# Token squares on another engine and a new order of key and value steps in a fused attention and expert layer

**Trace summary.** One profiled execution on the slowest core, in us unless ns is written; L12 is line 12 of the kernel. 1 busy time (PEld: TensorE's weight loads), 2 busy tenths in 40 slices (PEclk: granted clock), 3 DMA queues, 4 the chain that ended last, 5 costly groups with the idle time before them and its releaser, 6 DMA issues.

```text
span 608.1 us, 5572 instructions; the slowest of 8 cores (594.3 to 608.1 us)
## 1 busy us (share of the span) xinstructions
PE 452.1 (74%) x1726; PEld 208.7 (34%) x1726; DVE 325.1 (53%) x791; ACT 218.6 (36%) x556; POOL 166.9 (27%) x168
## 2 busy tenths in 40 slices
PE   3999959988999688879576746766764865666665
PEld 2897847645766234334122201210210220000000
DVE  4757975331642656944294476357348447533442
ACT  4622243321132266573135334224233432422222
POOL 3011111111152514433334423323333232333300
PEclk9999969998688678878769765755766566555555
DMA  8979732634189999999999999999999999999994
GB/s 235 325 270 327 272 86 78 217 86 139 44 250 275 337 335 322 333 320 344 330 331 328 334 325 334 330 337 317 337 338 333 339 335 330 335 331 323 338 329 133
DMA packets 27181, 172.75 MB, mean 284 GB/s; under 512 B 3984, under 2 KB 4112, under 8 KB 9104
## 3 DMA queue, kind: packets, MB, share of 16 engines
q0 software_dynamic: 18432, 134.23, 66.8%
q1 hardware_dynamic: 8720, 38.17, 19.4%
HBM read 171.86 MB, written 0.52 MB: 283 GB/s over the span
## 4 chain that ended last, share of the span: by engine, by line
DMA 41%; PE 33%; DVE 13%; issue 6%; ACT 6%; SPq 0%; POOL 0%; POOLq 0%; DVEq 0%; ACTq 0%
DMA rows<-in_table,expert 40%; PE out_ps L743 10%; DVE rows L1331 6%; PE out_ps L866 6%; PE wide_ps L743 4%; PE turn_ps L714 4%; DMA w_kv<-in_w_kv 2%; PE wide_ps L803 2%; PE wide_ps L763 1%; PE turn_ps L780 1%; PE turn_ps L743 1%; ACT act_out L1043 1%; PE wide_ps L722 1%; PE turn_ps L731 1%; ACT diag L1046 1%
## 5 line engine op out<-in xcount | busy, mean ns | idle before, releaser
L866 PE MATMUL out_ps<-rows,diag 128*64 128x512 f32 x512 | 207.4, 908 | 123.6 <-ACT diag L1046 122.8
L1331 DVE CUSTOM_DVE_ANT_0 rows<-rows,h 128x1024 f32<-128x1024 f32 x128 | 156.1, 1224 | 155.5 <-DMA rows<-in_table,expert 154.4
L660 POOL DMA_INDIRECT rows<-in_table,expert x128 | 137.2, 1072 | 281.4 <-PE out_ps L866 255.8
L866 PEld LDWEIGHTS out_ps<-rows,diag 128*64 128x64 f32 x512 | 34.5, 178 | 257.7 <-ACT diag L1046 247.8
L1041 ACT ACTIVATE act_out<-act_in 128x1 f32<-128x1 f32 x128 | 25.9, 202 | 244.4 <-DVE act_in L1331 240.0
L1046 ACT ACTIVATE diag<-ident_dup,act_out 128x64 f32<-128x64 f32 x128 | 44.5, 348 | 4.2
L1043 ACT ACTIVATE act_out<-act_out,gate 128x1 f32<-128x1 f32 x128 | 37.7, 294 | 4.3
L665 POOL TENSOR_TENSOR group_r<-group_r,minus_half 128x8 f32<-128x8 f32 x11 | 20.0, 1821 | 49.1 <-DVE group_r L1177 49.0
L743 PE MATMUL out_ps<-w_hi,x_hi 128*128 128x512 f32 x56 | 25.5, 456 | 10.6 <-DVE w_kv_lo L1242 10.6
L833 PE MATMUL turn_ps<-wq_pair,h2T 128*64 128x256 f32 x160 | 24.4, 454 | 0.0
L743 PE MATMUL out_ps<-w_kv_lo,x_hi 128*128 128x512 f32 x56 | 24.3, 433 | 0.0
(11 more groups left out here) (192 smaller groups left out, 582.8 us busy)
## 6 DMA issues: line engine op xcount, KB each, us to landing
wq_pair<-in_wq SPq DMA_DIRECT2D x3, 2048.0 KB, 8.8
w_conv<-in_w_conv SPq DMA_DIRECT2D x5, 1024.0 KB, 12.5
w_kv<-in_w_kv SPq DMA_DIRECT2D x8, 512.0 KB, 11.3
x_tok<-in_x_tok SPq DMA_DIRECT2D x8, 512.0 KB, 12.9
w_out<-in_w_out SPq DMA_DIRECT2D x1, 4096.0 KB, 16.4
wq_late<-in_wq SPq DMA_DIRECT2D x2, 2048.0 KB, 14.7
x_t<-in_x_t SPq DMA_DIRECT2D x5, 512.0 KB, 7.8
w_q<-in_w_q SPq DMA_DIRECT2D x1, 2048.0 KB, 17.3
```

Of the source, the lines that this page charges most:

```text
L660: pool.indirect_dma_start(rows[b][:], None, table, bass.IndirectOffsetOnAxis(ap=expert[:, g:g + 1], axis=0)).then_inc(gathered[b], 16)
L866: last = pe.matmul(sum_place(g // SLOTS, half), diag[g % DIAGS][:], rows[ROW_PLACE[g]][:, D + half * HALF:D + (half + 1) * HALF], start=Fa ...
L1331: dve.tensor_tensor_reduce(out=row[:, 0:D], in0=row[:, 0:D], in1=h2[g // SLOTS][:], scale=1.0, scalar=0.0, op0=ALU.mult, op1=ALU.add, accu ...
```

**Timings so far.**

- median of 3 runs: 607.72 us (607.08 to 616.23)
- the profiled execution: 610.27 us, span of its slowest core 608.1 us
- spans of the 8 cores: 594.3 to 608.1 us
- mean granted TensorE clock of a core: 0.729 to 0.80

**Task.**

```python
h = rmsnorm(x, norm1_g)
q, k, v, cf_a, cf_gate, sc_b, sc_c, sc_x = split(h @ w_in)
q, k = rmsnorm(q, q_norm_g), rmsnorm(k, k_norm_g)       # per group of 64 columns
a = diff_attention(q, k, v, lam)                        # causal, 4 heads
u = silu(group_layernorm(causal_conv31(cf_a * sigmoid(cf_gate))))
c = sc_b * causal_conv3(sc_c * sc_x)
x = x + concat(a, u, c) @ w_out
# expert layer: 8 heads x 16 experts chosen for each token out of 16384
h2 = rmsnorm(x, norm2_g)
expert, g = top16(product_keys(h2 @ wq))                # product_keys: 2 x 128 keys a head
act = gelu(dot(u_tab[expert], h2))
x = x + sum(g * act * v_tab[expert])
```

**Modification.** The squares of the token rows, whose sums give each token's norm, move from VectorE to ScalarE. In the prologue, tile 3's values come before its keys, tile 2's keys are turned after tile 3's values, and the mean and variance of the convolution's norm, the splits and the token norms are put in between. All eight key steps of tile 4 come before tile 3's keys are turned; none is put behind the combine step; tile 4's keys and values swap places in the accumulator. What is still due of tile 5's keys (their turn) goes behind the late key steps of tiles 6 and 7. Of tile 5's values, four steps stay in slot 0 and the rest goes to slot 1, and the values of tiles 6 and 7 are dealt over slots 2 to 5, not 1 to 4. One load waits for tile 3's keys as well.

```diff
--- before.py
+++ after.py
@@ -145,7 +145,7 @@
 
 
 
-ROOM = {"scores": 1, "turn_probs": 1, "combine": 2, "turn_a": 1, "add_x": 3, "turn_h2": 2, "copy_query": 2}
+ROOM = {"scores": 1, "turn_probs": 1, "turn_a": 1, "add_x": 3, "turn_h2": 2, "copy_query": 2}
 
 
 def prologue():
@@ -165,10 +165,10 @@
     steps += [("token_rms", 0), ("value_out", 0), ("value_out", 1), ("key_sums", 0), ("conv_in", 0), ("key_norm", 0), ("key_sums", 1)]
     steps += [("conv_in", 1), ("turn_k", 0), ("key_norm", 1), ("glu",), ("taps", 0), ("conv_in", 2), ("turn_k", 1), ("taps", 1)]
     steps += [("q",), ("split_x", 2), ("taps", 2), ("q_norm",), ("conv_in", 3), ("taps", 3), ("split_x", 3), ("conv_in", 4), ("constants",)]
-    steps += keys_of(2) + [("short",), ("token_rms", 1), ("turn_q",), ("ln_mean",), ("key_sums", 2), ("key_norm", 2), ("split_x", 4)]
-    steps += values_of(2) + [("value_out", 2), ("turn_k", 2), ("ln_var",)]
-    steps += keys_of(3) + [("token_rms", 2), ("key_sums", 3), ("key_norm", 3), ("split_x", 5)]
-    steps += values_of(3) + [("value_out", 3), ("token_rms", 3)]
+    steps += keys_of(2) + [("token_rms", 1), ("short",), ("turn_q",), ("key_sums", 2), ("key_norm", 2)]
+    steps += values_of(2) + [("ln_mean",), ("value_out", 2), ("split_x", 4), ("token_rms", 2)]
+    steps += values_of(3) + [("turn_k", 2), ("ln_var",), ("value_out", 3)]
+    steps += keys_of(3) + [("split_x", 5), ("token_rms", 3), ("key_sums", 3), ("key_norm", 3)]
 
     ahead = keys_of(AHEAD[0]) + values_of(AHEAD[0]) + keys_of(AHEAD[1])
     later = []
@@ -191,18 +191,16 @@
 
                     later.extend([(at + 2, ("key_sums", n)), (at + 6, ("key_norm", n)), (at + 10, ("turn_k", n))])
 
-    fill(3)
+    fill(KT)
     put(("turn_k", 3))
-    fill(2)
     for step in attention_steps(0) + query_steps(0, 0):
         if step == ("copy_match", 0, 0):
 
-            steps += [x[1] for x in later] + [("key", n, k) for k in range(KT) for n in LATE[1:]]
-            later.clear()
+            steps += [("key", n, k) for k in range(KT) for n in LATE[1:]]
         put(step)
         fill(ROOM.get(step[0], 0) + (step == ("scores", 0, 0)))
-    assert not ahead and not later
-    return steps + [("key_sums", LATE[1])]
+    assert not ahead
+    return steps + [x[1] for x in later] + [("key_sums", LATE[1])]
 
 
 PROLOGUE = prologue()
@@ -217,10 +215,10 @@
             at[first + i * (last - first) // len(steps)].append(step)
 
     first, *rest = [values_of(n) + [("value_out", n)] for n in LATE]
-    at[0] += first + [("key_norm", LATE[1]), ("key_sums", LATE[2])]
-    at[1] += [("key_norm", LATE[2]), ("turn_k", LATE[1])]
+    at[0] += [("key_norm", LATE[1]), ("key_sums", LATE[2])] + first[:4]
+    at[1] += [("key_norm", LATE[2]), ("turn_k", LATE[1])] + first[4:]
     at[2] += [("turn_k", LATE[2])]
-    spread([x for steps in rest for x in steps], 1, 5)
+    spread([x for steps in rest for x in steps], 2, 6)
     spread(query_steps(0, 1), 3, 9)
     for s in range(PIECES):
         for p in range(1, PAIRS):
@@ -241,7 +239,7 @@
 
     places = {"W": 2, "T": 2, "K": 1, "V": 1}
 
-    special = {("key", 1): "V", ("value", 0): "W", ("value", 1): "W",
+    special = {("key", 1): "V", ("value", 0): "W", ("value", 1): "W", ("key", AHEAD[0]): "V", ("value", AHEAD[0]): "K",
                ("key", LATE[1]): "T", ("key", LATE[2]): "W", ("value", LATE[0]): "W"}
     kind = {"own": "T", "conv_in": "T", "q": "W", "turn_q": "T", "key": "K", "value": "V", "turn_k": "T", "ln_mean": "T",
             "ln_var": "T", "scores": "W", "turn_probs": "W", "outputs": "T", "combine": "T", "turn_a": "T",
@@ -568,6 +566,7 @@
             sp.dma_start(w_out[:], a["w_out"]).then_inc(w_out_loaded, 16)
 
             sp.wait_ge(*full("value", 3))
+            sp.wait_ge(*full("key", 3))
             sp.dma_start(x_mid[:], a["x_own"][0]).then_inc(x_own_loaded, 16)
 
             sp.wait_ge(*full("value", AHEAD[0]))
@@ -903,6 +902,12 @@
                 act.activation(conv_z[:, 2 * j:2 * j + 2, first:], place("conv_in", j)[:, 0:2 * COLS].rearrange("p (c t) -> p c t", c=2)[:, :, first:],
                                ACT.Sigmoid if j == GATE_PAIR else ACT.Copy).then_inc(drains("conv_in", j), 1)
 
+            def token_squares(s):
+                for n in range(2 * s, 2 * s + 2):
+                    x = x_tok[n % 4][:]
+                    act.wait_ge(x_tok_loaded[n % 4], 16 * (n // 4 + 1))
+                    act.activation(x, x, ACT.Square, accum_out=tok_ms[:, n:n + 1]).then_inc(tok_squared, 1)
+
             def split_w(c, k):
 
                 if c == k == 0:
@@ -1051,7 +1056,7 @@
                     act.wait_ge(stored, 32 * s)
                 act.activation(out_sb[0:T], sum_place(s, 0), ACT.Copy).then_inc(out_kept[0], 1)
 
-            run({"constants": constants, "own": own_norm, "conv_in": conv_in, "split_w": split_w, "split_x": split_x, "q": q,
+            run({"constants": constants, "own": own_norm, "token_rms": token_squares, "conv_in": conv_in, "split_w": split_w, "split_x": split_x, "q": q,
                  "turn_q": turn_q, "key_sums": key_sums, "value_out": value_out, "turn_k": turn_k, "ln_var": ln_var, "exp": exp, "copy_probs": copy_probs,
                  "combine_squares": combine_squares, "copy_a": copy_a, "add_x": mid_squares, "h2": h2_scale, "copy_h2": copy_h2,
                  "copy_query": copy_query, "copy_turned": copy_turned, "copy_match": copy_match, "choose": choose, "dot": weigh, "sum": lambda g: None, "end": end})
@@ -1159,11 +1164,6 @@
 
             def token_rms(s):
                 at = slice(2 * s, 2 * s + 2)
-                for n in range(2 * s, 2 * s + 2):
-                    x = x_tok[n % 4][:]
-                    dve.wait_ge(x_tok_loaded[n % 4], 16 * (n // 4 + 1))
-                    dve.tensor_tensor_reduce(out=x, in0=x, in1=x, scale=1.0, scalar=0.0, op0=ALU.mult, op1=ALU.add,
-                                             accum_out=tok_ms[:, n:n + 1]).then_inc(tok_squared, 1)
                 dve.wait_ge(tok_squared, 2 * s + 2)
                 dve.tensor_scalar(tok_ms[:, at], tok_ms[:, at], 1.0 / D, RMS_EPS, ALU.mult, ALU.add).then_inc(tok_asked, 1)
                 dve.wait_ge(tok_asked, s + 1)
```

**Estimate beforehand.** DMA transfers bound the kernel once gathering runs; before that TensorE's order of steps sets the first gather. There 7 - 1.4 + 4.5 = 10 us, plus about 1 us behind it: 607.7 - 11 = 596.5 us, range 590 to 603.

**Effect.** The edit saved 2.5% of the run time.

The changed kernel took 592.27 us (median; 592.03 to 594.0), the kernel before 607.95 us beside it: 0.9753 of the time, 95% interval 0.9728 to 0.9778, or 15.7 us less. Compared again later, the same kernel took 593.26 us and the one before 598.25 us: 0.990 (0.9872 to 0.9927), about 6 us less. Times are medians of all executions, while ratios leave out the clearly slow ones (in some executions part of the chip is granted a lower clock), so the two differ a little.

The account below looks back on a forecast made before the run.

Parts of the forecast that it names:

- DMA-bound gathers start earlier: Gather phase: DMA transfers bound the kernel once gathering runs, so the gain is what brings the gathers forward; 10 us expected.
- Tile 2's turn: Prologue, TensorE: removing the 7.14 us idle time before tile 2's keys are turned and some slower matmuls gives about 7 us.
- the steps ahead of attention: Before attention: three steps of 0.7 us move ahead; one is only moved, two hid a latency, so about 1.4 us lost.
- less 1.2 us of a new wait: Prologue: deduction within the 7 us for waiting until tile 2's values are copied out of their single place.
- The two fill steps: Behind attention's combine step: they hid a latency, so moving them ahead of attention loses about 1.4 us.
- Tile 5's keys turned behind the late key steps: After the match: its copy no longer waits behind this turn, so the first gather goes at about 158.5 us, 4.5 us gained.
- The split of tile 5's values over two slots: Expert slots: the first expert sum no longer waits for all these values, filling some idle DMA time, about 1 us more.
- Almost one for one: Whole kernel: time by which the gathers come forward becomes time saved at the end nearly in full; 10 us at first gather.

**Why the prediction came out as it did.**

The prediction was 596.5 us, 11 us less (607.7 less 11 is 596.7), and 592.27 us was measured, 15.7 us less. About 6 of these 15.7 us are the change's. The other 10 are the kernel before, which took 10 us longer in that comparison than in two later ones. The range held the measured time, and that is in good part luck: the sum behind it is too high for what the change does and had nothing of the rest. Taken off the 598.25 us of a later comparison, the same 11 us give 587 us, and 593.26 us was measured there.

**What the change is worth.** The main cause of its gain is the one forecast: DMA-bound gathers start earlier. In a comparison in which the kernel before took 598.25 us, the whole change took 593.26 us, a ratio of 0.990 or 6 us, with the first gather at 151.1 us in the median of the cores, 8.1 us earlier.

**Where the other 10 us came from.** In the first comparison the kernel before took 607.95 us; in two later ones, on two chips, it took 597.34 and 598.25 us, while the changed kernel took 592.27 us in the first comparison and 593.26 us in the one of the later two in which it was timed. About 6 of these 10 us are the distance of two cores from the rest. In the profiled execution cores 2 and 3 were granted 0.81 of full clock from 160 to 200 us, TensorE was busy for 39.45 of these 40 us, and both took 608.1 us, against 594.3 to 601.8 us for the other six. The prediction read its rows from core 2, the slowest, and took them for the kernel's own, although the list of cores showed the pair at a mean clock of 0.73 and the rest at 0.79 to 0.80. That the low clock kept TensorE full on those two cores is shown inside two traces of the kernel before; that it did so in each of its executions in the first comparison is not, as only one was profiled.

The last 4 us are open. They lie in the other six cores, which at the usual clock took up to 601.8 us and needed 410 to 414 us from their first gather to their last; in the later profile of the same kernel such cores took up to 596.9 us and needed 406 to 410 us. Nor does anything show that the change makes a low pair rarer: in the later comparison cores 0 and 1 had a mean clock of 0.73 to 0.78 in four of the changed kernel's 12 executions, which took 598.6 to 610.8 us, and the kernel before had such a pair in three of 23 (600.4 to 604.1 us).

**Tile 2's turn, put at about 7 us back.** TensorE idled 7.14 us before it turned tile 2's keys; this went, and a wait of 1.73 us for tile 2's values came in its place. The match is 4.8 us earlier (145.9 to 141.1 us in the median of the cores at the usual clock), and the first gathers say the same: 8.1 us less the 3.3 us of tile 5's turn below. The prediction had 5.6 us for this part with the steps ahead of attention.

**What carries it.** The prediction credited the move of the squares and the new order together. With only the squares put back on VectorE the kernel took 597.39 us, no better than the 597.34 us of the kernel before beside it; with only the order of the prologue put back, 594.5 us; with the squares moved and nothing else changed, 596.68 us against 598.25. The new order needs the squares to be away: with them on VectorE, the convolution's reciprocal is late, ScalarE copies tile 3's values late, and TensorE waits 3.23 us at a new point. The step of the prediction that missed here is "less 1.2 us of a new wait": that wait took 1.73 us, and the order makes a second one on the single value place, which only the move of the squares keeps at 0.22 us.

**The two fill steps (key or value matmuls put into a wait) taken from behind attention's combine step, put at a loss of 1.4 us.** They hid nothing. On core 4 the attention turn came 7.3 us after the combine step before (121.49 to 128.81) and 5.3 us after it now (118.64 to 123.93). ScalarE's timeline of before shows why:

```profile
124.11 0.69 ACT L944 ACTIVATE values<-out_ps,tok_r 128x512 f32<-128x512 f32 x1 [4.34 <-PE out_ps L743]
124.69 0.59 ACT L978 ACTIVATE o_norm<-turn_ps 128x512 f32<-128x512 f32 x1
```

The fill steps were tile 4's last value steps, and ScalarE held the combine's squares back until it had copied these values. Taking them away gave 2 us on this stretch, which made up for the three steps of 0.7 us moved ahead of attention.

**Tile 5's keys turned behind the late key steps, put at 4.5 us.** Right in kind, too large by 1.2 us. With it alone undone the first gather is 3.3 us later and the kernel takes 595.5 us, 0.9953 of the time before. The match is copied 0.8 us after it is done, but VectorE's chain to the expert numbers, 7 us behind tile 5's norm, now ends last, as was forecast.

**The split of tile 5's values over two slots, put at 1 us.** No gain shows. With the expert slots filled as before the kernel took 590.88 us, 0.9895 (0.9803 to 0.9987), against 0.990 for the whole change, which cannot tell 1 us either way. The profiles point to a loss instead. With the new slots the first gather into a buffer over the value weights waits 8.18 us for tile 7's values, which come one slot later, and half of the cores send their last gather at 562 to 565 us; with the old slots all eight send it by 560.8 us. The slowest core took 589.6 to 591.9 us in 12 executions of the whole change and 587.9 to 589.5 us in three with the old slots, leaving out those with a low-clocked pair.

**Almost one for one.** This step was too high: of 8 us at the first gather about 6 reach the end. The rest is lost in the gather phase, and the new slots are the first suspect for it: from the first gather to the last, cores at the usual clock took 406 to 410 us in the kernel before, 405 to 413 us in the changed kernel, and 405 to 407 us in the changed kernel with the old slots. That they are the whole of it is not shown, as the ratio with the old slots, 0.9895, is also about 6 us.

**What to carry to other kernels.**

Before a slowest core's rows are taken for the kernel's, look at the clock and span of all cores: if a pair is lower and longer, read the forecast from an undisturbed core, and time the kernel before again before its difference to the new one is believed. A step that fills a wait on one engine brings work to the others, in order: ask whose queue its copy-out enters, and what stands behind it. When the parts of a change act on one chain, undo them one at a time; here the one that looked like a helper (the squares) carried what the showpiece (the order) could not give alone, and a part that nobody doubted (the new slots) may have cost 2 us. Where a part moves work between slots, look at all cores: on core 4 alone it seemed to come out even.

**What the runs showed of the hardware.**

From 160 to 200 us, where TensorE is nearly full, a core at 0.95 had it busy for 34.8 of 40 us with a DMA share of 0.91, a core at 0.81 for 39.45 of 40 us with 0.82.

A token square of 128x1024 elements with its sum took 1.22 us plus 0.08 us for reading the sum on VectorE and 1.05 us plus 0.19 us on ScalarE, so the move was even in engine time; what it bought was the order in which VectorE got to the rest.
